# Differential attention of a decoder trunk: its first six units move between the k steps of the value projection

## The chip, the cores and the metric

The kernel runs on one core of one Trainium2 chip. The metric is the device time of one execution in microseconds (us). Three runs of the kernel before gave 727.69, 727.74 and 728.26 us; the median is 727.74 us.

## What is computed

A sequence of 256 tokens with 1024 channels goes through one layer of native sparse attention with a feed-forward block, then through one layer of differential attention with a feed-forward block, all in float32. The change lies in the differential layer. Cut to what matters:

```python
kv = rmsnorm(x, kv_norm_g) @ kv_w            # 1024 key columns, 1024 value columns
q  = rmsnorm(x, g) @ w_q                     # 1024 columns: 8 heads x 2 x 64
q, k = partial_rope(q), partial_rope(k)
s = einsum('bqhcd,bkhcd->bhcqk', q, k) / 8   # two score maps (c = 0, 1) of each head
p = masked_softmax(s, causal)
a = p[:, :, 0] - lam * p[:, :, 1]            # the difference of the two
o = einsum('bhqk,bkhd->bqhd', a, v)          # 8 heads of 128 value columns
x = x + (rmsnorm(o, subln_g) * (1 - lam_init)).reshape(B, S, 1024) @ w_out
```

There are 8 heads and two tiles of 128 queries. The kernel works on **units**: unit u holds one pair of heads (u // 2) and one query tile (u % 2). So there are eight units. An even unit has 128 keys in view and an odd one 256.

## The kernel before

Each engine runs its own program, written out by hand in `build`, in order; semaphores connect them. There is no scheduler: what stands ahead of an instruction in the same program is done first.

**Projections.** Keys, queries and values are six column groups g = 0 to 5 of 512 columns: 0 and 1 are keys, 2 and 3 queries, 4 and 5 values. The weights of a group arrive in two chunks of 1 MB, so there are twelve chunks c = 0 to 11 (`C_KV + c` in the code); the sync engine's queue loads chunk c when the staging slot of chunk c - 2 is free. A chunk c is split in two before TensorE uses it: ScalarE writes the high part (`split`, L867) as soon as chunk c - 2 has been used (`in_used`), and VectorE the rest (L1221). The first chunk of the attention's output projection is split in the same row, as the thirteenth: c = 12. TensorE then makes three products for each of 4 k steps and 2 token tiles, 24 products of 512 columns to a chunk (`project`, L389; `three`, L354). Two pairs of banks of the accumulator (`psA`, four banks) take the groups in turn. After a group's second chunk its sums are taken out: keys and queries by ScalarE with a rotary step on VectorE (L1242), values half by ScalarE (L1154) and half by VectorE (L1594).

**Transposes of keys and queries.** `dk_transposes` (L708) stands between the chunks of group 3 and `dq_transposes` (L720) between the chunks of group 4. They use the four free banks (`psT`, `psO`).

**The units.** All eight units stand behind the last value product. For each unit TensorE makes the scores (`diff_scores`, L743, into `psA`); VectorE takes the row maxima (L1458) and their negative (L1461); ScalarE the exponentials with their sums (`exps`, L1059); VectorE the reciprocals (L1465), the factor (L1618) and the difference of the two maps (L1622), in one function `mix_probs`; TensorE transposes it (`diff_transpose`, L760, into `psT`); VectorE copies it to `aT` (L1651); TensorE makes the products with the values (`diff_pv`, L771, into `psO`); VectorE scales them (`out_heads`, L1626) and ScalarE squares them for a norm per head (`head_squares`, L1175). Scores run two units ahead of the transposes, and value products one unit behind them.

**What follows.** GpSimd splits the thirteenth weight's successor, c = 13, by itself (L825, L829) from the last value product on. When the squares of units 0 to 3 are there, it makes the norms of the first four heads (L258 to L247) and scales them (L267); TensorE transposes the scaled heads (`heads_T`, L792) and starts the output projection (`out_project`).

Of the kernel before, what the change touches and what calls it, by code (L numbers as in the profile page):

```python
# [30 lines left out]
P = 128  # L31
# [83 lines left out]
def build(nc, a_x, a_cols, a_ident, a_mask, a_groups, a_phi, a_wo, a_ffn_in, a_ffn_out, a_kv, a_dq, a_do, a_final, a_out):  # L115
    with ExitStack() as ctx:
# [48 lines left out]
        aT = arena[:, 2048:3072].rearrange("p (s h b q) -> p s h b q", s=2, h=2, b=2)  # L165
# [184 lines left out]
        def _(pe_):  # L350
# [38 lines left out]
            def project(s0, h_hi, h_lo, out, width, k_tiles, h_waits=None, between=None):  # L389

                for half in range(2):
# [18 lines left out]
                    last.then_inc(sem["in_used"], 1)  # L410
# [309 lines left out]
            def dq_transposes():  # L720

                pe_.wait_ge(sem["rope_done"], 4 + 4)
                for i in range(4):
                    pe_.wait_ge(sem["dk_act"], i + 1)
                    pe_.wait_ge(sem["dk_dve"], i + 1)
                    for mi in range(2):
                        for t in range(TT):
                            last = pe_.transpose(free_banks[i][:, (mi * TT + t) * P:(mi * TT + t + 1) * P],
                                                 tokB[:, t, 2 * (2 * i + mi):2 * (2 * i + mi) + 2, :].rearrange("p h d -> p (h d)"), ident[:, :])
# [10 lines left out]
            pe_.wait_ge(sem["dq_act"], 2)  # L740
            pe_.wait_ge(sem["dq_dve"], 2)

            def diff_scores(u):  # L743
                hp, t = u // TT, u % TT
                nk = (t + 1) * P
                if u < 2:

                    pe_.wait_ge(sem["proj_act"], NG + 5 + u)
                    pe_.wait_ge(sem["proj_dve"], NG + 5 + u)
# [10 lines left out]
            def diff_transpose(u):  # L760

                t = u % TT
                pe_.wait_ge(sem["dmixed"], 2 * (u + 1))
                if u >= 2:
                    pe_.wait_ge(sem["dT_ready"], u - 1)
                for e in range(2):
                    for b in range(t + 1):
                        last = pe_.transpose(psT[:, u % 2, (e * 2 + b) * P:(e * 2 + b + 1) * P], probs[:, u % 2, e, 0, b * P:(b + 1) * P], ident[:, :])
                last.then_inc(sem["dT_bank"], 1)

            def diff_pv(u):  # L771
                hp, t = u // TT, u % TT
                pe_.wait_ge(sem["dT_ready"], u + 1)
                if u >= 2:
                    pe_.wait_ge(sem["do_ready"], 2 * (u - 1))
                for e in range(2):
                    h = 2 * hp + e
                    for b in range(t + 1):
                        last = mm(psO[:, u % 2, e * DV:(e + 1) * DV], aT[:, u % 2, e, b, :], vals[:, b, h * DV:(h + 1) * DV],
                                  start=b == 0, stop=b == t)  # L780
                last.then_inc(sem["do_bank"], 1)

            ND = DH // 2 * TT
# [70 lines left out]
        def _(act):  # L854
# [286 lines left out]
            act.wait_ge(sem["rstd"], 3)  # L1141
            for c in range(12):
                g = c // 2
                if c % 2:
                    act.wait_ge(sem["in_used"], C_KV + c + 1)
                    for t in range(TT):
                        bank = psA[:, 2 * (g % 2) + t, :]
                        r = rstd[:, t:t + 1]
                        if g < 4:
                            dst = tokA if g < 2 else tokB  # L1150
                            last = act.activation(dst[:, t, 8 * (g % 2):8 * (g % 2) + 8, :], bank.rearrange("p (h d) -> p h d", d=HD),
                                                  ACT.Copy, scale=r)
                        elif t == 1:
                            last = act.activation(vals[:, t, (g - 4) * 512:(g - 3) * 512], bank, ACT.Copy, scale=r)  # L1154
                    last.then_inc(sem["proj_act"], 1)
                if c == 6:
                    for i in range(4):
                        act.wait_ge(sem["dk_bank"], i + 1)
                        act.activation(keysT[0:64, 0, i * 512:(i + 1) * 512], free_banks[i][0:64, :], ACT.Copy).then_inc(sem["dk_act"], 1)
                    act.wait_ge(sem["lam_sum"], 2)  # L1160
                    act.activation(lame, lam2, ACT.Exp).then_inc(sem["lam_exp"], 1)
                if c == 8:

                    for i in range(0, 4, 2):
                        act.wait_ge(sem["dq_bank"], i + 1)
                        act.activation(qrT[:, 2 * i:2 * i + 2, :].rearrange("p m q -> p (m q)"), free_banks[i], ACT.Copy).then_inc(sem["dq_act"], 1)
                if c < 11:
                    split(C_KV + c + 2)

# [5 lines left out]
            def head_squares(u):  # L1175

                hp, t = u // TT, u % TT
                for e in range(2):
                    h = 2 * hp + e
                    act.wait_ge(sem["do_ready"], 2 * u + e + 1)  # L1180
                    act.activation(arena[:, 3072 + (2 * u + e) * P:3072 + (2 * u + e + 1) * P], o_tok[:, t, h, :], ACT.Square,
                                   accum_out=sq_sub[:, t * DH + h:t * DH + h + 1]).then_inc(sem["do_sq"], 1)
            exps(0, 0, "d", free_diff)
            exps(1, 1, "d", free_diff)
            for u in range(ND):
                if u + 2 < ND:
                    exps(u + 2, u % TT, "d", free_diff)
                if u >= 2:
                    head_squares(u - 2)
            head_squares(ND - 2)  # L1190
            head_squares(ND - 1)
# [20 lines left out]
        def _(dve):  # L1212
# [369 lines left out]
            for c in range(12):  # L1582
                g = c // 2
                if c % 2:
                    dve.wait_ge(sem["in_used"], C_KV + c + 1)
                    if g < 4:
                        dst = tokA if g < 2 else tokB
                        dve.wait_ge(sem["proj_act"], NG + g + 1)
                        dve.sem_inc(sem["proj_dve"], 1)
                        v8 = dst[:, :, 8 * (g % 2):8 * (g % 2) + 8, :]  # L1590
                        rope(v8, v8, 8)
                    else:
                        dve.wait_ge(sem["rstd"], 3)
                        dve.tensor_scalar(vals[:, 0, (g - 4) * 512:(g - 3) * 512], psA[:, 2 * (g % 2), :], rstd[:, 0:1], None, ALU.mult).then_inc(sem["proj_dve"], 1)  # L1594
                if c == 6:
                    for i in range(4):
                        dve.wait_ge(sem["dk_bank"], i + 1)
                        dve.tensor_copy(keysT[64:128, 1, i * 512:(i + 1) * 512], free_banks[i][64:128, :]).then_inc(sem["dk_dve"], 1)
                if c == 8:
                    for i in range(1, 4, 2):  # L1600
                        dve.wait_ge(sem["dq_bank"], i + 1)
                        dve.tensor_copy(qrT[:, 2 * i:2 * i + 2, :].rearrange("p m q -> p (m q)"), free_banks[i]).then_inc(sem["dq_dve"], 1)
                if c < 11:
                    split(C_KV + c + 2)
            dve.wait_ge(sem["lam_exp"], 1)
            dve.tensor_tensor(neg_lam, lame[:, 1:2], lame[:, 0:1], sub).then_inc(sem["lam_diff"], 1)
            dve.wait_ge(sem["lam_diff"], 1)
            dve.tensor_scalar(neg_lam, neg_lam, -LAM_INIT, None, ALU.add).then_inc(sem["lam_ready"], 1)
            dve.wait_ge(sem["lam_ready"], 1)
# [26 lines left out]
            maxima(0, 0, "d")  # L1636
            maxima(1, 1, "d")
            for u in range(ND):
                nb = u % TT + 1
                if u < ND - 1:  # L1640
                    mix_probs(u)
                if u + 2 < ND:
                    maxima(u + 2, u % TT, "d")
                if u == ND - 2:
                    mix_probs(ND - 1)
                if u >= 2:
                    out_heads(u - 2)
                dve.wait_ge(sem["dT_bank"], u + 1)
                if u >= 2:
                    dve.wait_ge(sem["do_bank"], u - 1)  # L1650
                dve.tensor_copy(aT[:, u % 2, :, 0:nb, :], psT[:, u % 2, :].rearrange("p (e b q) -> p e b q", e=2, b=2)[:, :, 0:nb, :]).then_inc(sem["dT_ready"], 1)  # L1651
# [109 lines left out]
```

## Time and profile before

| what | value |
|---|---|
| median of the timed runs | 727.74 us |
| span of the profiled execution, first to last instruction | 726.2 us |
| around the span, median less span | 1.5 us |
| TensorE busy over the span | 678.7 us (93%) |
| VectorE busy | 495.4 us (68%) |
| ScalarE busy | 396.3 us (55%) |
| GpSimd busy | 34.2 us (5%) |
| chain that ended last, share of TensorE | 79% |

The profile is of one execution. Its own time outside the trace isn't given apart from the timed runs, so the span of 726.2 us and the 1.5 us around it stand for it. The busy shares are of the whole span, which is mostly feed-forward work that the change does not touch; the stretch around the differential units is read by itself in the rows below, in us from the start of the span.

### The profile page before, as it was taken

To read this page: it belongs to the slowest core of one execution; us is meant where nothing else is said; L and a number is where in the kernel's file an instruction comes from. 1 tells how busy PE (TensorE), PEld (TensorE's weight loads), DVE (VectorE), ACT (ScalarE), POOL (GpSimd) and SP (SyncE) were. 2 spreads that over 40 slices of the span, in tenths; PEclk is the share of its full clock that TensorE was granted. 3 is DMA by queue.
4 is the path that set the end of the run, shared out by engine and by line. 5 is a ranking of instruction groups with operands and counts; after the bars stand their busy time and mean duration, and the time that the engine had idled before them with its cause. 6 is when DMAs were issued, how large, how long until landed. Compare 5 with 4: busy or idle time off the path is not lost.

```text
span 726.2 us, 11618 instructions
## 1 busy us (share of the span) xinstructions
PE 678.7 (93%) x4100; PEld 584.9 (81%) x4100; DVE 495.4 (68%) x926; ACT 396.3 (55%) x769; POOL 34.2 (5%) x61
## 2 busy tenths in 40 slices
PE   5999897999989999999999999887989999999995
PEld 4998555666889999999997788655889999999994
DVE  6387459685487777776668656687577777776675
ACT  5454325653485555555556455364585555555554
POOL 0200034000000000000000100302000000000000
PEclk9999999999999999999999999989999999999998
DMA  7465053000435554444551554420536554545521
GB/s 263 158 211 180 17 215 116 2 1 0 178 142 203 199 199 182 172 176 177 188 214 58 176 181 168 172 87 1 179 142 210 195 200 170 182 174 181 200 83 59
DMA packets 19614, 109.10 MB, mean 150 GB/s; under 512 B 2432, under 2 KB 2816, under 8 KB 10240
## 3 DMA queue, kind: packets, MB, share of 16 engines
q1 hardware_dynamic: 19584, 108.71, 41.7%
q8 instruction: 18, 0.29, 0.2%
q14 instruction: 12, 0.10, 0.0%
HBM read 107.65 MB, written 1.05 MB: 150 GB/s over the span
## 4 chain that ended last, share of the span: by engine, by line
PE 79%; DVE 11%; ACT 4%; DMA 2%; issue 1%; POOL 1%; SPq 0%; POOLq 0%; DVEq 0%; ACTq 0%
PE psA L356 11%; PE psA L357 11%; PE psA L358 11%; PE psT L452 6%; PE psO L454 6%; PE psO L452 6%; PE psO L453 6%; PE psT L454 6%; PE psT L453 6%; PE psO L613 2%; PE psA L585 2%; PE psO L637 2%; DVE win_lo L1221 2%; DMA stage<-in_w_group 2%; DVE stat L1458 1%
## 5 line engine op out<-in xcount | busy, mean ns | idle before, releaser
L1302 DVE TENSOR_TENSOR win_lo<-stage,win_hi 128x1024 fp32r<-128x1024 f32 x90 | 109.2, 1217 | 6.0 <-ACT win_hi L919 6.0
L1318 DVE SCALAR_TENSOR_TENSOR arena<-psO,prm,arena 128x255 f32<-128x255 f32 x84 | 40.1, 477 | 90.7 <-ACT arena L937 90.7
L919 ACT ACTIVATE win_hi<-stage 128x1024 fp32r<-128x1024 f32 x92 | 96.0, 1050 | 7.0 <-PE psA L358 6.4
L452 PE MATMUL psT<-hA_hi,win_hi 128*128 128x256 f32 x336 | 95.0, 283 | 1.7 <-DVE hA_lo L1237 1.7
L452 PE MATMUL psO<-hA_hi,win_hi 128*128 128x256 f32 x336 | 95.1, 283 | 0.0
L453 PE MATMUL psO<-hA_lo,win_hi 128*128 128x256 f32 x336 | 95.1, 283 | 0.0
L454 PE MATMUL psO<-hA_hi,win_lo 128*128 128x256 f32 x336 | 95.1, 283 | 0.0
L454 PE MATMUL psT<-hA_hi,win_lo 128*128 128x256 f32 x336 | 95.1, 283 | 0.0
L453 PE MATMUL psT<-hA_lo,win_hi 128*128 128x256 f32 x336 | 95.1, 283 | 0.0
L1221 DVE TENSOR_TENSOR win_lo<-stage,win_hi 128x1024 fp32r<-128x1024 f32 (+3 forms) x56 | 62.3, 1152 | 32.8 <-ACT win_hi L867 32.5
L937 ACT ACTIVATE arena<-psO,prm 128x256 f32<-128x256 f32 x42 | 23.7, 565 | 89.6 <-PE psO L454 89.6
L356 PE MATMUL psA<-wout_hi,act_hi 128*128 128x512 f32 x176 | 69.1, 393 | 0.2 <-DVE act_lo L1358 0.2
L357 PE MATMUL psA<-wout_lo,act_hi 128*128 128x512 f32 x176 | 69.0, 392 | 0.0
L358 PE MATMUL psA<-wout_hi,act_lo 128*128 128x512 f32 x176 | 68.5, 389 | 0.0
L867 ACT ACTIVATE win_hi<-stage 128x1024 fp32r<-128x1024 f32 (+3 forms) x54 | 51.2, 998 | 29.4 <-PE psA L358 12.8
L452 PEld LDWEIGHTS psT<-hA_hi,win_hi 128*128 128x128 f32 x336 | 64.3, 191 | 3.6 <-issue 2.1
L356 PE MATMUL psA<-win_hi,hA_hi 128*128 128x512 f32 (+3 forms) x160 | 61.2, 383 | 6.1 <-DVE win_lo L1221 5.5
L453 PEld LDWEIGHTS psT<-hA_lo,win_hi 128*128 128x128 f32 x336 | 64.3, 191 | 1.5
L452 PEld LDWEIGHTS psO<-hA_hi,win_hi 128*128 128x128 f32 x336 | 64.5, 192 | 0.0
L453 PEld LDWEIGHTS psO<-hA_lo,win_hi 128*128 128x128 f32 x336 | 64.5, 192 | 0.0
L454 PEld LDWEIGHTS psO<-hA_hi,win_lo 128*128 128x128 f32 x336 | 64.5, 192 | 0.0
L454 PEld LDWEIGHTS psT<-hA_hi,win_lo 128*128 128x128 f32 x336 | 64.3, 191 | 0.0
(244 smaller groups left out, 1385.7 us busy)
## 6 DMA issues: line engine op xcount, KB each, us to landing
stage<-in_w_ffn_in SPq DMA_DIRECT2D x44, 1024.0 KB, 5.5
stage_out<-in_w_ffn_out SPq DMA_DIRECT2D x44, 516.0 KB, 3.5
stage<-in_w_kv SPq DMA_DIRECT2D x8, 1024.0 KB, 4.8
stage<-in_w_group SPq DMA_DIRECT2D x5, 1024.0 KB, 5.1
stage<-in_w_phi SPq DMA_DIRECT2D x4, 1024.0 KB, 4.9
stage<-in_w_nsa_out SPq DMA_DIRECT2D x4, 1024.0 KB, 4.9
stage<-in_w_dq SPq DMA_DIRECT2D x4, 1024.0 KB, 4.9
stage<-in_w_dout SPq DMA_DIRECT2D x4, 1024.0 KB, 4.8
```

Source lines behind the costliest of these rows:

```text
L356: mm(out, xh, wh, start=start, stop=False)
L357: mm(out, xh, wl, start=False, stop=False)
L358: return mm(out, xl, wh, start=False, stop=stop)
L452: mm(o, win_hi[:, slot, cs], hA_hi[:, k, :], start=k == 0, stop=False)
L453: mm(o, win_hi[:, slot, cs], hA_lo[:, k, :], start=False, stop=False)
L454: last = mm(o, win_lo[:, slot, cs], hA_hi[:, k, :], start=False, stop=k == KT - 1)
L867: act.activation(win_hi[:, s % 2, cs], stage[:, n % 2, cs], ACT.Copy).then_inc(sem["in_hi"], 1)
L919: act.activation(win_hi[:, slot, h * W // 2:(h + 1) * W // 2], stage[:, slot, h * W // 2:(h + 1) * W // 2], ACT.Copy).then_inc(sem["in_hi" ...
L937: act.activation(conv[:, b, g, :], (psT, psO)[g][:, b, 0:S], ACT.Identity, bias=prm[:, b, 4 * g + 3:4 * g + 4], scale=prm[:, b, 4 * g + 2: ...
L1221: last = dve.tensor_tensor(win_lo[:, s % 2, cs], stage[:, n % 2, cs], win_hi[:, s % 2, cs].bitcast(F32), sub)
L1302: last = dve.tensor_tensor(win_lo[:, slot, cs], stage[:, slot, cs], win_hi[:, slot, cs].bitcast(F32), sub)
L1318: dve.scalar_tensor_tensor(conv[:, b, g, k:S], (psT, psO)[g][:, b, 0:S - k], prm[:, b, 4 * g + 2 - k:4 * g + 3 - k], conv[:, b, g, k:S], A ...
```

## The change

Six of the eight units' scores, and four units' softmax and transposes, are moved ahead into the value projection.

- `project` takes a table `after_k` of what TensorE does behind a k step of a group. The groups 4 and 5 get such a table (`during`).
- The key transposes move from group 3 to group 2. The query transposes are cut in two: banks 0 and 1 between the chunks of group 3, banks 2 and 3 behind the first chunk of group 4. All of them now use the two banks of `psT`.
- The value groups 4 and 5 accumulate in `psO`, both in the same two banks, so that `psA` is free for scores. Group 5 therefore waits until group 4's sums have been taken out.
- The transposed differences of all units get their own room (`diff_aT`), and the value products stand in one block behind the projection, two units to a step for the first six.
- On ScalarE and VectorE a chunk's `split` now comes first in each turn of the loop over chunks, and the units' work stands behind it: maxima of unit 0 in turn 7, of unit 1 in turn 8, and so on. GpSimd and the sync queue keep their programs.

The core of the diff (left out: the moved but unchanged helper functions and comments):

```diff
@@ project
-            def project(s0, h_hi, h_lo, out, width, k_tiles, h_waits=None, between=None):
+            def project(s0, h_hi, h_lo, out, width, k_tiles, h_waits=None, between=None, after_k={}):
...
-                    last.then_inc(sem["in_used"], 1)
+                        if k == k_tiles - 1:
+                            last.then_inc(sem["in_used"], 1)
+                        if kk in after_k:
+                            after_k[kk]()
@@ TensorE, differential layer
-            for g in range(6):
-                if g >= 2:
-                    pe_.wait_ge(sem["proj_act"], NG + g - 1)
-                    pe_.wait_ge(sem["proj_dve"], NG + g - 1)
-                hh, hl = (hB_hi, hB_lo) if g in (2, 3) else (hA_hi, hA_lo)
-                project(C_KV + 2 * g, hh, hl, [psA[:, 2 * (g % 2) + t, :] for t in range(TT)], 512, 4,
-                        {0: 2 * KT, 2: 3 * KT}.get(g), {3: dk_transposes, 4: dq_transposes}.get(g))
...
-            diff_scores(0)
-            diff_scores(1)
-            for u in range(ND):
-                if u + 2 < ND:
-                    diff_scores(u + 2)
-                diff_transpose(u)
-                if u >= 1:
-                    diff_pv(u - 1)
+            during = {4: {1: only_scores(1), 3: lambda: dq_transposes((2, 3)), 4: only_scores(2), 5: only_T(0), 7: scores_T(3, 1)},
+                      5: {1: only_scores(4), 3: only_T(2), 5: scores_T(5, 3)}}
+            for g in range(6):
...
+                if g == 4:
+                    diff_scores(0)
+                if g == 5:
+
+                    pe_.wait_ge(sem["proj_act"], NG + 5)
+                    pe_.wait_ge(sem["proj_dve"], NG + 5)
+                hh, hl = (hB_hi, hB_lo) if g in (2, 3) else (hA_hi, hA_lo)
+                out = [(psA[:, 2 * (g % 2) + t, :] if g < 4 else psO[:, t, :]) for t in range(TT)]
+                project(C_KV + 2 * g, hh, hl, out, 512, 4, {0: 2 * KT, 2: 3 * KT}.get(g),
+                        {2: dk_transposes, 3: lambda: dq_transposes((0, 1))}.get(g), during.get(g, {}))
+            for u in range(4, 8):
+                if u + 2 < 8:
+                    diff_scores(u + 2)
+                diff_transpose(u)
+                diff_pv(2 * u - 8)
+                if u < 7:
+                    diff_pv(2 * u - 7)
@@ ScalarE, loop over chunks c
+                if c < 11:
+                    split(C_KV + c + 2)
...
+                if 7 <= c < 11:
+
+                    exps(c - 7, (c - 7) % TT, "d", free_diff)
...
+            for u in range(4, ND):
+                exps(u, u % TT, "d", free_diff)
+                if u >= 6:
+                    head_squares(2 * u - 12)
+                    head_squares(2 * u - 11)
+            for u in range(4, ND):
+                head_squares(u)
@@ VectorE, loop over chunks c
+                if c < 11:
+                    split(C_KV + c + 2)
...
+                if c == 8:
...
+                    maxima(1, 1, "d")
+                    mix_probs(0)
+                if c == 9:
+                    copy_aT(0)
+                    maxima(2, 0, "d")
+                    mix_probs(1)
+                if c == 10:
+                    copy_aT(1)
+                    maxima(3, 1, "d")
+                    mix_probs(2)
+                    copy_aT(2)
+                    maxima(4, 0, "d")
+                    mix_probs(3)
+            copy_aT(3)
+            maxima(5, 1, "d")
+            for u in range(4, ND):
+                mix_probs(u)
+                if u + 2 < ND:
+                    maxima(u + 2, u % TT, "d")
+                copy_aT(u)
+                if u >= 5:
+                    out_heads(2 * u - 10)
+                    out_heads(2 * u - 9)
```

Three places of the order show it. TensorE before, the seam between chunks 10 and 11 (`win_hi`, `win_lo` are the two parts of the weights; `in_hi` and `in_lo` say that a chunk's parts are written):

```order
L356 MATMUL psA<-win_hi,hA_hi 128x512
L357 MATMUL psA<-win_lo,hA_hi 128x512
L358 MATMUL psA<-win_hi,hA_lo 128x512
L356 MATMUL psA<-win_hi,hA_hi 128x512 [waits in_lo,in_hi]
L357 MATMUL psA<-win_lo,hA_hi 128x512
```

Chunk 11 follows chunk 10 with nothing between. TensorE after, from the middle of chunk 10 to the same seam (`keysT`, `qrT`: scores; `psT<-ident,arena`: the transposes of a unit, which wait for its difference `dmixed`):

```order
L757 MATMUL psA<-keysT,qrT 128x2x128 [waits dprobs,dsmax,dq_act]
L758 MATMUL psA<-cmask,identb 128x2x128
L757 MATMUL psA<-keysT,qrT 128x2x128
L758 MATMUL psA<-cmask,identb 128x2x128
L358 MATMUL psO<-win_hi,hA_hi 128x512
...
L360 MATMUL psO<-win_hi,hA_lo 128x512
L772 MATMUL psT<-ident,arena 128x128 [waits dT_ready,dmixed]
L772 MATMUL psT<-ident,arena 128x128
L358 MATMUL psO<-win_hi,hA_hi 128x512 [waits in_lo,in_hi]
```

The scores of unit 4 stand in the middle of chunk 10, and the transposes of unit 2 between chunk 10 and chunk 11. VectorE after, turn 10 of the loop over chunks, from the split of c = 12 to the difference of unit 2 (L1640 copies unit 1's transposed difference, L1487 and L1490 are the maxima of unit 3):

```order
L1250 TENSOR_TENSOR win_lo<-stage,win_hi 128x1024 [waits in_hi] x2
L1640 COPY arena<-psT 128x512 [waits dT_bank]
L1487 TENSOR_REDUCE stat<-psA 128x4 [waits dscores]
L1490 TENSOR_SCALAR stat<-stat 128x4 [waits dsmax]
L1494 RECIPROCAL stat<-stat 128x4 [waits dprobs]
L1619 SCALAR_TENSOR_TENSOR stat<-stat 128x2 [waits drecip]
L1623 SCALAR_TENSOR_TENSOR arena<-arena,stat 128x128 [waits dfactor]
L1623 SCALAR_TENSOR_TENSOR arena<-arena,stat 128x128
```

In the kernel before, the split is followed there by taking out the last value group; the units' instructions come behind that.

## Rows read from the trace of the kernel before

**Rows 1.** Busy time by stretch (core 0; us, busy and count of each engine, TensorE clock, DMA share, GB/s).

```profile
441.80:465.50 23.70, 23.69 (x113) 19.82 (x114) 12.83 (x15) 10.61 (x13) 0.00 (x0) 1.00 0.54 184
465.50:503.30 37.80, 27.25 (x130) 17.99 (x128) 30.54 (x78) 20.82 (x99) 11.78 (x20) 0.86 0.18 67
```

**Rows 2.** Timeline of PE (start us, duration us, engine, line, operation, idle before).

```profile
465.26 0.39 PE L358 MATMUL psA<-win_hi,hA_lo 128*128 128x512 f32 x1
465.49 0.59 PE L756 MATMUL psA<-keysT,qrT 128*128 128x256 f32 x2
...
466.58 1.10 PE L756 MATMUL psA<-keysT,qrT 128*128 128x512 f32 x2
...
471.81 1.19 PE L756 MATMUL psA<-keysT,qrT 128*128 128x256 f32 x2 [3.05 <-ACT arena L1059]
...
482.56 1.02 PE L756 MATMUL psA<-keysT,qrT 128*128 128x512 f32 x2
...
484.50 0.60 PE L768 MATMUL psT<-ident,arena 128*128 128x128 f32 x4
```

**Rows 3.** Timelines of DVE and ACT behind the ends of chunks 9 and 10.

```profile
454.81 0.75 DVE L1594 TENSOR_SCALAR vals<-psA,stat 128x512 f32<-128x512 f32 x1 [1.98 <-PE psA L358]
456.48 2.36 DVE L1221 TENSOR_TENSOR win_lo<-stage,win_hi 128x1024 fp32r<-128x1024 f32 x2 [0.92 <-ACT win_hi L867]
...
460.25 2.01 ACT L867 ACTIVATE win_hi<-stage 128x1024 fp32r<-128x1024 f32 x2 [2.85 <-PE psA L358]
...
461.34 2.36 DVE L1221 TENSOR_TENSOR win_lo<-stage,win_hi 128x1024 fp32r<-128x1024 f32 x2 [2.50 <-ACT win_hi L867]
```

**Rows 4.** Timeline of DVE, work of the units in the block.

```profile
480.72 0.62 DVE L1622 SCALAR_TENSOR_TENSOR arena<-arena,stat 128x128 f32<-128x128 f32 x2
481.25 0.68 DVE L1458 TENSOR_REDUCE stat<-psA 128x4 f32<-128x512 f32 x1
...
482.05 0.60 DVE L1629 TENSOR_SCALAR tokB<-psO,stat 128x128 f32<-128x128 f32 x2
482.57 0.41 DVE L1651 COPY arena<-psT 128x256 f32<-128x256 f32 x1
482.90 0.17 DVE L1465 RECIPROCAL stat<-stat 128x4 f32<-128x4 f32 x1
...
483.36 0.88 DVE L1622 SCALAR_TENSOR_TENSOR arena<-arena,stat 128x256 f32<-128x256 f32 x2
484.70 1.23 DVE L1458 TENSOR_REDUCE stat<-psA 128x4 f32<-128x1024 f32 x1 [0.46 <-PE psA L757]
...
486.56 0.68 DVE L1651 COPY arena<-psT 128x512 f32<-128x512 f32 x1
```

**Rows 5.** Costliest lines of ACT, 465.4 to 503.2 (busy us, mean ns, idle before).

```profile
L1181 ACT ACTIVATE arena<-tokB 128x128 f32<-128x128 f32 x16 | 4.8, 308 | 3.1 <-DVE tokB L1629 3.1
```

**Rows 6.** Timelines of POOL, DVE and PE: a subtraction beside VectorE, the norms' chain.

```profile
467.76 4.64 POOL L829 TENSOR_TENSOR win_lo<-stage,win_hi 128x1024 fp32r<-128x1024 f32 x2
...
467.77 2.35 DVE L1461 TENSOR_SCALAR stat<-stat 128x4 f32<-128x4 f32 x1
...
495.65 0.38 POOL L258 TENSOR_SCALAR stat<-stat 128x8 f32<-128x8 f32 x1 [23.25 <-ACT arena L1181]
...
501.01 0.66 PE L797 MATMUL psT<-ident,tokB 128*128 128x128 f32 x4 [0.69 <-POOL tokB L267]
...
503.28 0.47 PE L356 MATMUL psA<-win_hi,hB_hi 128*128 128x512 f32 x1 [0.61 <-issue]
```

**Rows 7.** Busy time by stretch of 1 us (columns as in the first group).

```profile
470.00:471.00 1.00, 0.00 (x0) 0.00 (x0) 1.00 (x2) 0.84 (x5) 1.00 (x2) 0.95 0.00 0
...
477.00:478.00 1.00, 1.00 (x2) 0.15 (x1) 0.00 (x0) 0.00 (x0) 0.00 (x0) 0.64 0.92 377
...
494.00:495.00 1.00, 0.00 (x0) 0.00 (x0) 0.93 (x5) 1.00 (x6) 0.00 (x0) 0.90 0.00 0
...
498.00:499.00 1.00, 0.82 (x6) 0.63 (x5) 0.80 (x2) 0.68 (x4) 0.73 (x4) 0.90 0.00 0
```

More of the change, by code:

```diff
@@ L164, in build @@
         pT = arena[:, 2048:6144].rearrange("p (s t h q) -> p s t h q", s=2, t=4, h=4)
-        aT = arena[:, 2048:3072].rearrange("p (s h b q) -> p s h b q", s=2, h=2, b=2)
+        diff_aT = [arena[:, a:a + 256 * (t + 1)].rearrange("p (h b q) -> p h b q", h=2, b=t + 1)
+                   for hp in range(DH // 2) for t, a in enumerate((2048 + hp * 768, 2304 + hp * 768))]
+        head_sq = qT[:, :, :].rearrange("p m q -> p (m q)")
         conv = arena[:, 0:1024].rearrange("p (s g q) -> p s g q", s=2, g=2)
@@ L765, in diff_transpose @@
                     pe_.wait_ge(sem["dT_ready"], u - 1)
+                else:
+                    pe_.wait_ge(sem[("dq_act", "dq_dve")[u]], 2)
                 for e in range(2):
@@ L775, in diff_pv @@
                     pe_.wait_ge(sem["do_ready"], 2 * (u - 1))
+                else:
+                    pe_.wait_ge(sem["proj_act"], NG + 6)
+                    pe_.wait_ge(sem["proj_dve"], NG + 6)
                 for e in range(2):
@@ L1140, in _ @@
             h_hi(hB_hi, O_AG + KT, 2, 2 * KT)
[L1141 to L1168, printed above, removed]
             def free_diff(u):
@@ L1180, in head_squares @@
                     act.wait_ge(sem["do_ready"], 2 * u + e + 1)
-                    act.activation(arena[:, 3072 + (2 * u + e) * P:3072 + (2 * u + e + 1) * P], o_tok[:, t, h, :], ACT.Square,
+                    act.activation(head_sq[:, (2 * u + e) * P:(2 * u + e + 1) * P], o_tok[:, t, h, :], ACT.Square,
                                    accum_out=sq_sub[:, t * DH + h:t * DH + h + 1]).then_inc(sem["do_sq"], 1)
[L1183 to L1189, printed above, removed]
@@ L1581, in _ @@
             h_lo(hB_lo, hB_hi, O_AG + KT)
[L1582 to L1609, printed above, removed]
             ND = DH // 2 * TT
@@ L1635, in heads_lo, with copy_aT @@
                                          hB_hi[:, 2 * b:2 * b + 2, :].rearrange("p m q -> p (m q)").bitcast(F32), ALU.mult, sub).then_inc(sem["oT_lo"], 1)
-            maxima(0, 0, "d")
-            maxima(1, 1, "d")
-            for u in range(ND):
+            def copy_aT(u):
                 nb = u % TT + 1
-                if u < ND - 1:
-                    mix_probs(u)
+                dve.wait_ge(sem["dT_bank"], u + 1)
+                dve.tensor_copy(diff_aT[u], psT[:, u % 2, :].rearrange("p (e b q) -> p e b q", e=2, b=2)[:, :, 0:nb, :]).then_inc(sem["dT_ready"], 1)
@@ new lines, in _ @@
+            for c in range(12):
+                g = c // 2
+                if c % 2:
+                    dve.wait_ge(sem["in_used"], C_KV + c + 1)
+                    if g < 4:
+                        dst = tokA if g < 2 else tokB
+                        dve.wait_ge(sem["proj_act"], NG + g + 1)
+                        dve.sem_inc(sem["proj_dve"], 1)
+                        v8 = dst[:, :, 8 * (g % 2):8 * (g % 2) + 8, :]
+                        rope(v8, v8, 8)
+                    else:
+                        dve.wait_ge(sem["rstd"], 3)
+                        dve.tensor_scalar(vals[:, 0, (g - 4) * 512:(g - 3) * 512], psO[:, 0, :], rstd[:, 0:1], None, ALU.mult).then_inc(sem["proj_dve"], 1)
+                if c < 11:
+                    split(C_KV + c + 2)
+                if c == 4:
+                    for i in range(4):
+                        dve.wait_ge(sem["dk_bank"], i + 1)
+                        dve.tensor_copy(keysT[64:128, 1, i * 512:(i + 1) * 512], free_banks[i][64:128, :]).then_inc(sem["dk_dve"], 1)
+                if c in (6, 8):
+                    i = c - 5
+                    dve.wait_ge(sem["dq_bank"], i + 1)
+                    dve.tensor_copy(qrT[:, 2 * i:2 * i + 2, :].rearrange("p m q -> p (m q)"), psT[:, 1, :]).then_inc(sem["dq_dve"], 1)
+                if c == 7:
+                    dve.wait_ge(sem["lam_exp"], 1)
+                    dve.tensor_tensor(neg_lam, lame[:, 1:2], lame[:, 0:1], sub).then_inc(sem["lam_diff"], 1)
+                    maxima(0, 0, "d")
+                    dve.wait_ge(sem["lam_diff"], 1)
+                    dve.tensor_scalar(neg_lam, neg_lam, -LAM_INIT, None, ALU.add).then_inc(sem["lam_ready"], 1)
+                if c == 8:
+                    dve.wait_ge(sem["lam_ready"], 1)
+                    maxima(1, 1, "d")
[11 more added lines that the diff above has]
+                    mix_probs(3)
```

69 lines of the change are left out of this document (47 added, 22 removed).

## The prediction

> **What bounds the kernel now.** I first read the busy time by stretch [rows 1]. While the value projection runs (441.8 to 465.5) TensorE is busy without a gap, 23.69 of 23.70 us, and VectorE and ScalarE for only 12.83 and 10.61. Behind it, from 465.5 to the first product of the output projection at 503.3, VectorE is the fullest engine (30.54 of 37.80) and TensorE has gaps. The chain of waits agrees: it runs along TensorE through the projections, and then goes back and forth between VectorE's maxima and differences, TensorE's scores and ScalarE's exponentials. So the units' work is a stretch of 37.8 us paced by VectorE, beside a stretch of 23.7 us paced by TensorE in which VectorE has 10.9 us to spare. The change lays one over the other. What decides is not the spare time but the order: TensorE does its work in order, so a transpose that stands between two k steps and waits for VectorE holds back every product behind it.
>
> **What moves into the value projection.** TensorE gets six score groups. An even unit's takes 1.09 us (465.49 to 466.58), an odd one's 1.94 (482.56 to 484.50) [rows 2]: 3 x 1.09 + 3 x 1.94 = 9.1 us. Four transposes take 0.60 us, the next operation starting about 0.16 before the end (a product of 0.39 is followed after 0.23) [rows 2], so 0.44 for an odd unit and half of it for an even one: 1.3 us together. The key and query transposes are as many as before; half of the query ones go ahead of this stretch, at no net cost, and they were on TensorE's path before too. That makes 10.4 us of moved work.
>
> Then the waits. VectorE's turn begins with the split of a chunk's weights, which needs ScalarE's high part, which needs the chunk in the same slot to be used up. Behind chunk 10 the high part starts at 460.25 and VectorE ends at 461.34 + 2.36 = 463.70: 3.45 us after the chunk [rows 3]. Behind chunk 9 VectorE first takes out the values; it ends at 458.84, 4.03 us after 454.81 [rows 3]. The pieces that follow in the turn [rows 4]: maxima with their negative 0.80 (481.25 to 482.05) for an even unit, and 1.23 + 0.12 = 1.35 for an odd one; a difference 0.46 + 0.62 = 1.08 or 0.46 + 0.88 = 1.34, its reciprocal and factor (482.90 to 483.36) included; a copy 0.33 (482.57 to 482.90) or 0.60 to 0.68. A k step is 6 products of 0.23, 1.38.
>
> - Transpose of unit 0 (inside chunk 9): 3.45 + 0.68 (a query copy) + 1.35 + 1.08 = 6.6 us after chunk 8; TensorE fills 0.9 (eight transposes) + 1.38 + 1.09 + 1.38 = 4.7 of it. Held 1.8.
> - Transpose of unit 1 (behind chunk 9): 4.03 + 0.33 + 0.80 + 1.34 = 6.5 us after the chunk, of which unit 3's scores fill 1.94. Held 4.6.
> - Transpose of unit 2 (behind chunk 10): 3.45 + 0.60 + 1.35 + 1.08 = 6.5 us, and nothing stands before it on TensorE. Held 6.5.
> - Transpose of unit 3 (inside chunk 11): VectorE needs about 0.4 + 0.33 + 0.80 + 1.34 = 2.9 us from the transpose of unit 2; two k steps and unit 5's scores give TensorE 4.7. Not held, and the exponentials of unit 3 that those scores want have over 4 us.
>
> The holds are 12.9 us. Queued behind them are chunks 10 and 11, and the split of c = 12 and all later softmax work, which wait for these chunks in turn. The stretch grows by 10.4 + 12.9 = 23.3 us. The sync queue's loads ask for slots that come free later and are wanted later still; with a DMA share of 0.54 in this stretch [rows 1] I cost them at nothing. If that cover failed, a late load would add to the holds.
>
> **What is left behind the last value product.** I follow VectorE, in us after that product. Values 0.2 + 0.7, copy of unit 3 0.6, reduction of unit 5 1.23: 2.7. The negative of the maxima then meets GpSimd's subtraction, as today: it took 2.35 us, until 470.12, the middle of the two subtractions of 467.76 to 472.40 [rows 6]; 470.12 is 4.6 after the product. Difference of unit 4: 5.7. Maxima of unit 6, the negative perhaps held to the second subtraction's end at 6.9; copy 7.3; difference of unit 5 8.6. Unit 7's scores start on TensorE at about 7.2, after the transpose of unit 4 and twelve value products, which I take at the transposes' 0.11 each, and end at 9.2; reduction 10.5; copy 11.2; heads of units 0 and 1 12.3 (0.52 each unit, 482.05 to 482.57 [rows 4]); difference of unit 6 13.4; its transpose and copy 14.2; heads of units 2 and 3 15.3. The squares (0.31 each [rows 5]) end at 15.9. From there GpSimd's norms to the first head transposes take 501.01 - 495.65 = 5.4 us, and these to the first output product 503.28 - 501.01 = 2.3 [rows 6]: 23.6. The block shrinks from 37.8 by 14.2.
>
> At full clock the sum is 23.3 - 14.2 = +9.1 us.
>
> **The clock.** The granted clock of 470 to 471 is 0.95 and of 477 to 478 0.64 [rows 7]: the lower of the two levels, 1.2 instead of 2.4 GHz, stood from about 470.9 to 477.7. Before it TensorE had been idle, 3.05 us until 471.81 [rows 2]. It then worked 5.9 us at half speed, a loss of 2.9. A second fall, in 494 to 495 and back in 498 to 499 (0.90 each), stood 3.4 us, a loss of at most 1.7. The value projection has none today. The holds of 4.6 and 6.5 us are longer than that idle time, and what follows them are dense products on the path. I take 2.9 for each, and for the block 2.9, which is the 4.6 of both falls cut to its length (23.6 of 37.8). That is 8.7; bounds are 0 and twice that. The loss in the old block is already inside its 37.8.
>
> The sum is 9.1 + 8.7 = +17.8. The profiled span is 726.2; with the 1.5 us around it, which makes it the median of the runs, I predict 745.5 us.
>
> **Rivals.**
> - *The clock holds.* The waits come as worked out, but TensorE keeps its higher level through the value projection, and perhaps through the block. For it: today's block keeps the higher level most of the time (mean 0.86) with TensorE busy only 27.25 of 37.80 us [rows 1]. Against it: two of the holds are longer than the idle time that cost it today. Then +9.1 to +12.0: 736.8 to 739.7 us.
> - *Differences held too.* The subtraction of 2.35 us [rows 6] held an operation with one input from the buffer. If it holds differences as well, that of unit 4 ends only behind the second subtraction, at 6.9 + 0.6 instead of 5.7: about +1.7, 747.2 us. The Trainium skill, SBUF — State Buffer, section "SBUF: two separate sides", says that a VectorE operation with two inputs from the buffer and a GpSimd operation that reads it shut each other out, whichever starts first keeping the ports for its whole length; by that rule this rival would hold. No difference meets a subtraction in this trace, since the first ones start after 472.4, so I leave it a rival.
> - *The overlap works: faster.* If VectorE reached the differences of units 1 and 2 before TensorE reached their transposes, only 10.4 us would be added for 14.2 saved: -3.8, 723.9 us. For it speaks VectorE's idle 10.9 us, about what four units cost it. Against it: in the order, the split that waits for the end of the chunk stands ahead of the difference, and the transpose right behind the chunk. It decides once the three holds come to under 3.8 us together instead of 12.9.
>
> **How the numbers follow.** The forecast has 0.60, the clock that holds 0.20, the held differences 0.15, the faster case 0.05. About 0.2% (1.5 us) is what a measurement of this kernel can tell from no change. Only the faster case lies below that, so faster gets its 0.05; between it and the others lies little, which gets 0.01 of theirs, and slower has 0.94. The range goes from the clock that holds, 737, to 752: the forecast with three quarters more loss from the clock, which also takes in the held differences.
>
> **What would show it.** In the profile after: TensorE idle some 6 us before the transposes between chunks 10 and 11 and 4 to 5 before those behind chunk 9, both ended by VectorE's difference; VectorE idle while it waits for ScalarE's high part of c = 12; granted clock 0.5 in and after these holds; some 24 to 27 us from the last value product to the first output product. Wrong would be a value stretch under 34 us, or transposes that wait for nothing.

## The result, and the profile after

The changed kernel takes 745.14 us, median of 4 runs (741.99 to 748.5), against 727.72 for the kernel before; the ratio is 1.024, 95% interval 1.0217 to 1.0264. The change costs 17.4 us; 17.8 were forecast. The profiled execution took 741.99 us (span 740.2); it is the fastest of the four, at a mean granted clock of 0.982 where the others have 0.975 to 0.977.

The part of the program ahead of the key and value projections is the same code in every kernel here, but its end lies between 392.11 and 395.75 us in the profiled executions. So the traces are compared from there on, in stretches that are read from the starts of products:

| kernel | to chunk 8 | value stretch | block | sum | time (median, us) | ratio to before (95%) |
|---|---|---|---|---|---|---|
| before | 47.25 | 23.68 | 37.79 | 108.72 | 727.72 | |
| after | 48.62 | 49.39 | 27.42 | 125.43 | 745.14 | 1.0217 to 1.0264 |
| differences ahead of the splits | 48.58 | 35.52 | 29.86 | 113.96 | 731.11 | 1.002 to 1.0065 |
| only unit 2 ahead | 48.58 | 41.88 | 29.76 | 120.22 | 738.33 | 1.0126 to 1.0184 |
| holds filled | 48.55 | 45.81 | 29.65 | 124.01 | 740.72 | 1.0149 to 1.0195 |
| holds and block filled | 48.58 | 45.85 | 25.69 | 120.12 | 739.56 | 1.0121 to 1.0168 |
| GpSimd's split late | 48.57 | 49.96 | 23.39 | 121.92 | 741.48 | 1.0161 to 1.0204 |
| no split on GpSimd | 48.55 | 49.90 | 24.22 | 122.67 | 739.99 | 1.0136 to 1.0184 |
| before, no split on GpSimd | 47.22 | 23.68 | 34.01 | 104.91 | 725.20 | 0.9936 to 0.9976 |
| ahead, no split on GpSimd | 48.62 | 35.54 | 25.74 | 109.90 | 726.86 | 0.9972 to 1.0008 |
| all ahead | 48.57 | 32.96 | 19.30 | 100.83 | 721.68 | 0.9872 to 0.9925 |
| all ahead, filled | 48.59 | 33.01 | 19.26 | 100.86 | 719.70 | 0.9847 to 0.9895 |

"To chunk 8" runs from the first product of the projections to the first of chunk 8, the value stretch from there to the last value product (0.23 us after its start, the spacing of such products), the block from there to the first output product. The sum grew by 125.43 - 108.72 = 16.7 us. The stretches are of one execution each and the times are medians of several: taken against before, sum and time differ by up to 2.3 us (holds filled: 15.3 and 13.0), so a difference of 1 or 2 us between two kernels is not told by a sum alone.

These are the two stretches of after, by windows that follow them within 0.2 us; [rows 1] are those of before. Columns as there: busy time and count of PE, PEld, DVE, ACT and POOL, the granted clock, DMA share, GB/s.

```profile
440.73:490.28 49.55, 36.77 (x148) 26.61 (x146) 22.69 (x45) 16.32 (x43) 0.00 (x0) 0.90 0.25 89
490.28:517.54 27.26, 14.46 (x80) 11.06 (x81) 19.98 (x46) 13.72 (x67) 11.67 (x20) 0.87 0.16 59
```

The value stretch, where TensorE had no gap before, now has it busy for 36.8 of 49.6 us, at a mean clock of 0.90. TensorE's timeline in after shows where (start, duration, operation, idle before and who ended it; the transposes of line 772 are those of [rows 2]):

```profile
440.73 0.48 PE L358 MATMUL psO<-win_hi,hA_hi 128*128 128x512 f32 x1
...
454.90 0.44 PE L772 MATMUL psT<-ident,arena 128*128 128x128 f32 x2 [1.74 <-DVE arena L1623]
...
464.59 1.12 PE L772 MATMUL psT<-ident,arena 128*128 128x128 f32 x4 [4.57 <-DVE arena L1623]
...
479.67 0.69 PE L772 MATMUL psT<-ident,arena 128*128 128x128 f32 x2 [6.46 <-DVE arena L1623]
...
489.89 0.39 PE L360 MATMUL psO<-win_hi,hA_lo 128*128 128x512 f32 x1
...
517.54 0.47 PE L358 MATMUL psA<-win_hi,hB_hi 128*128 128x512 f32 x1 [0.61 <-issue]
```

Three transposes wait for VectorE's difference: unit 0 for 1.74 us, unit 1 for 4.57, unit 2 for 6.46. VectorE is late there because it stood still before: its work on a unit stands behind the split, which waits for the end of a chunk. The first three rows answer the splits of [rows 3], the others the held negative of [rows 6]:

```profile
458.12 0.75 DVE L1654 TENSOR_SCALAR vals<-psO,stat 128x512 f32<-128x512 f32 x1 [3.28 <-PE psO L360]
459.78 2.36 DVE L1250 TENSOR_TENSOR win_lo<-stage,win_hi 128x1024 fp32r<-128x1024 f32 x2 [0.92 <-ACT win_hi L894]
...
474.33 2.36 DVE L1250 TENSOR_TENSOR win_lo<-stage,win_hi 128x1024 fp32r<-128x1024 f32 x2 [9.80 <-ACT win_hi L894]
...
492.83 1.92 DVE L1490 TENSOR_SCALAR stat<-stat 128x4 f32<-128x4 f32 x1
494.66 0.16 DVE L1494 RECIPROCAL stat<-stat 128x4 f32<-128x4 f32 x1
494.86 2.18 DVE L1619 SCALAR_TENSOR_TENSOR stat<-stat 128x2 f32<-128x2 f32 x1
497.07 0.61 DVE L1623 SCALAR_TENSOR_TENSOR arena<-arena,stat 128x128 f32<-128x128 f32 x2
```

Ahead of unit 1's transpose VectorE waits 3.28 us for the end of chunk 9, takes out the values, and then waits 0.92 us for ScalarE's high part. In the third row it waits 9.80 us for the high part of c = 12, which waits for chunk 10 to end, which stands behind the held transpose of unit 1. In the two long holds themselves it is at work, from 459.78 and from 474.33 on. Of the four rows of the block the first three stand beside GpSimd's two subtractions:

```profile
492.38 4.64 POOL L856 TENSOR_TENSOR win_lo<-stage,win_hi 128x1024 fp32r<-128x1024 f32 x2
```

The granted clock (windows of 1 us; [rows 7] are those of before) falls in the two long holds and again in the block:

```profile
464.00:465.00 1.00, 0.41 (x2) 0.42 (x3) 0.53 (x2) 0.82 (x6) 0.00 (x0) 0.56 0.90 377
467.00:468.00 1.00, 1.00 (x4) 0.81 (x4) 0.00 (x0) 0.00 (x0) 0.00 (x0) 0.74 0.00 0
479.00:480.00 1.00, 0.33 (x2) 0.33 (x3) 0.61 (x2) 1.00 (x6) 0.00 (x0) 0.50 1.06 451
485.00:486.00 1.00, 1.00 (x5) 0.43 (x4) 0.00 (x0) 0.00 (x0) 0.00 (x0) 1.00 0.00 0
495.00:496.00 1.00, 0.00 (x0) 0.00 (x0) 1.00 (x1) 1.00 (x5) 1.00 (x1) 0.50 0.00 0
501.00:502.00 1.00, 1.00 (x2) 0.23 (x2) 0.00 (x0) 0.00 (x0) 0.00 (x0) 0.67 0.91 356
```

### The profile page after: what moved, and what is told of

The parts are those of the page before. It is cut to its first block, busy times and chain, and to the rows that moved or that the text cites. A ratio compares the mean times of both kernels' runs of the same rounds, so it can differ in the third digit from the quotient of the medians.

```text
span 740.2 us, 11616 instructions
## 1 busy us (share of the span) xinstructions
PE 679.1 (92%) x4100; PEld 585.6 (79%) x4100; DVE 493.8 (67%) x926; ACT 395.7 (53%) x769; POOL 34.2 (5%) x61
## 4 chain that ended last, share of the span: by engine, by line
PE 81%; DVE 10%; ACT 4%; issue 2%; DMA 1%; POOL 1%; SPq 0%; POOLq 0%; DVEq 0%; ACTq 0%
PE psA L358 11%; PE psA L359 11%; PE psA L360 11%; PE psT L457 5%; PE psO L459 5%; PE psO L458 5%; PE psO L457 5%; PE psT L459 5%; PE psT L458 5%; PE psO L618 2%; PE psO L642 2%; PE psA L590 2%; DVE win_lo L1250 2%; DVE stat L1487 1%; PE psO L358 1%
## 5 line engine op out<-in xcount | busy, mean ns | idle before, releaser
L358 PE MATMUL psA<-win_hi,hA_hi 128*128 128x512 f32 (+3 forms) x128 | 48.7, 380 | 5.0 <-DVE win_lo L1250 4.4
```

Of the source, the lines that this page charges most:

```text
L358: mm(out, xh, wh, start=start, stop=False)
```

## The experiments

My theory was that three things make the time: transposes that wait for differences behind splits, the lower clock that these waits leave behind, and a block that VectorE paces and GpSimd's subtractions lengthen. The rivals were that the waits only move when they are taken away, and that the clock falls whatever TensorE does.

### The holds

*Differences ahead of the splits.* Nothing is added; VectorE's work on a unit stands before the wait for the end of a chunk instead of behind the split that follows.

```diff
# VectorE
-                if c == 9:
+                if c == 8:
                     copy_aT(0); maxima(2, 0, "d"); mix_probs(1)
-                if c == 10:
+                if c == 9:
                     copy_aT(1); maxima(3, 1, "d"); mix_probs(2)
+                if c == 10:
                     copy_aT(2); maxima(4, 0, "d"); mix_probs(3)
# ScalarE, ahead of split(C_KV + 12)
+                if c == 10:
+                    exps(3, 1, "d", free_diff)
...
-                if 7 <= c < 11:
+                if 7 <= c < 10:
```

> The changed kernel with VectorE's unit work one place earlier: copy of unit 0, maxima of unit 2 and difference of unit 1 stand before the wait for the end of chunk 9 instead of behind the split after it, and copy 1, maxima 3 and difference 2 before the wait for chunk 10; ScalarE's exponentials of unit 3 stand before its high part of c = 12. Theory (the holds cost the time): TensorE's holds of 4.57 and 6.46 us go, and with them the low clock behind each (about 3.8 us): 745.1 - 11.0 - 3.8 = about 730 us, value stretch of about 34 to 36 us. Rival (the holds only move: the split that is now late holds the chunks behind it, or the block takes back what is won): less than 5 us won, 740 us or more.

Measured: 731.11 us. TensorE's timeline has no wait left before the transposes of units 1 and 2; those of units 0 and 3 keep 1.75 and 1.00 us:

```profile
456.39 0.44 PE L772 MATMUL psT<-ident,arena 128*128 128x128 f32 x2 [1.75 <-DVE arena L1625]
...
461.36 0.60 PE L772 MATMUL psT<-ident,arena 128*128 128x128 f32 x4
...
468.39 0.38 PE L772 MATMUL psT<-ident,arena 128*128 128x128 f32 x2
...
474.48 0.66 PE L772 MATMUL psT<-ident,arena 128*128 128x128 f32 x4 [1.00 <-DVE arena L1625]
```

The value stretch shortens by 13.9 us, and the clock in it is 1.00. The block lengthens by 2.4, with a mean clock of 0.77 instead of 0.87. So the rival holds for a small part.

*Only unit 2 ahead*: the second half of the same diff (from `-  if c == 10`) with the same lines on ScalarE.

> Only the second of the two holds is taken away (copy 1, maxima 3 and difference 2 before the wait for chunk 10, exponentials of unit 3 before the high part of c = 12); the hold of 4.57 us before the transpose of unit 1 stays. Theory: 6.46 us and the 2.8 us of low clock behind that hold go, about 736 us, and the two holds add up: what this wins and what is left add to what the first run wins. Rival (the holds only move): 740 us or more, as there.

Measured: 738.33 us, 2 more than expected. The value stretch wins 7.5 us and the block gives 2.3 back; the other hold still stands:

```profile
464.89 0.65 PE L772 MATMUL psT<-ident,arena 128*128 128x128 f32 x4 [4.57 <-DVE arena L1625]
...
473.56 0.38 PE L772 MATMUL psT<-ident,arena 128*128 128x128 f32 x2
```

In the value stretch the two holds add: 7.5 for the second, 6.4 more for the first. Together they are the 13.9, of which 11.0 is waiting.

### The clock

*Holds filled.* Products of data that is there anyway go into the bank of the coming transpose, which overwrites them, so the result is the same.

```diff
 def diff_transpose(u):
...
-    pe_.wait_ge(sem["dmixed"], 2 * (u + 1))
...  (the wait for the bank of the transpose to be free)
+    for i in range({1: 18, 2: 26}.get(u, 0)):
+        mm(psT[:, u % 2, :], hA_hi[:, i % 2, 0:P], hA_hi[:, 2:4, :]..., start=True, stop=True)
+    pe_.wait_ge(sem["dmixed"], 2 * (u + 1))
```

> The changed kernel with products whose result is overwritten put into the two holds: 18 of 128x512 before the wait of the transpose of unit 1 (4.1 us of 4.57) and 26 before that of unit 2 (6.0 of 6.46). The waits stay as long as they are; only TensorE's idling in them goes. Theory (idling costs the clock, beside the wait itself): the granted clock stays 1.00 through the value projection and about 4 us go, 741 us. Rival 1 (the clock falls from another cause, or falls later instead): no change, 745. Rival 2 (the added products delay the transposes or the chunks behind them): slower than 745.

Measured: 740.72 us. Value stretch 45.81 instead of 49.39, with the holds as long as before: 3.6 us of the stretch were the clock alone. In this profiled execution (744.41 us, the median being 740.72) the block was 2.2 us longer, its clock low from 491 to 502 and again from 505 to 508.

*Holds and block filled*: besides, 9 such products before the scores of unit 6, 15 before the transpose of unit 4 and 9 before the value product of unit 2.

```diff
+    fill({1: 18, 2: 26, 4: 15}.get(u, 0), psT[:, u % 2, :])  # fill: the loop of the last diff
+    pe_.wait_ge(sem["dmixed"], 2 * (u + 1))
...
+                if u == 4:  # ahead of diff_scores(6); the same at u == 5, ahead of diff_pv(2), with 5 for 3
+                    pe_.wait_ge(sem["dT_ready"], 3)
+                    fill(9, psT[:, 0, :])
```

> The changed kernel with the overwritten products in its two long holds, as before, and in the first waits of the block too: 9 before the scores of unit 6 (a wait of 2.27 us), 15 before the transpose of unit 4 (3.88) and 9 before the value product of unit 2 (2.29). Theory (idling costs the clock; with the holds alone filled the value projection won 3.6 us in its profile and the block gave 2.2 back, since its own waits let the clock fall): the granted clock stays 1.00 to the norms of the heads, the block takes 25 to 26 us instead of 29.9, and the time is about 737 us. Rival (the clock falls somewhere anyway and the sum stays): 740 to 741, as with the holds alone filled.

Measured: 739.56 us, between the two forecasts. Windows of this kernel by value stretch and block:

```profile
444.33:490.34 46.01, 43.15 (x193) 32.29 (x192) 22.69 (x45) 16.32 (x43) 0.00 (x0) 1.00 0.27 96
490.34:515.87 25.53, 20.15 (x113) 15.18 (x113) 19.98 (x46) 13.76 (x67) 11.75 (x20) 1.00 0.17 62
```

The clock is 1.00 in both, VectorE, ScalarE and GpSimd do the same work in the same time, and only TensorE's idling is gone. The sum of stretches is 125.43 - 120.12 = 5.3 us shorter than after's, and the time 5.6. That the clock falls from another cause is refuted. The last value product and unit 7's scores stand here:

```profile
489.95 0.39 PE L360 MATMUL psO<-win_hi,hA_lo 128*128 128x512 f32 x1
...
499.50 1.02 PE L757 MATMUL psA<-keysT,qrT 128*128 128x512 f32 x2
```

Whether the block's fill won anything over the holds' fill the times don't tell: their intervals overlap.

### GpSimd's split

*GpSimd's split late.*

```diff
 # GpSimd
-            split(C_DO + 1)
             heads_rstd(pool, 0, "sub0_step", "sub0_rstd", fused=False)
             ...
             scale_heads(pool, 1, "sub0_scaled")
+            split(C_DO + 1)
```

> The changed kernel with GpSimd's split of the weights of c = 13 behind its work on the heads instead of before it. Theory (VectorE's negative of the maxima of unit 5, 1.92 us, and its factor of unit 4, 2.18 us, are held by GpSimd's two subtractions, and both stand on the chain of the block): the negative takes 0.17 and the factor 0.22, the stretch from the last value product to the first output product shortens by about 3.7 us to 24, 741 us. Rival (VectorE waits there for something else, as the exponentials or the scores, or the subtractions now hold VectorE's work on the heads as long): less than 1.5 us won, 744 to 747 us.

Measured: 741.48 us. In VectorE's timeline of this kernel negative and factor are short, and the block takes 23.39 us instead of 27.42:

```profile
494.25 0.17 DVE L1489 TENSOR_SCALAR stat<-stat 128x4 f32<-128x4 f32 x1
...
494.53 0.22 DVE L1618 SCALAR_TENSOR_TENSOR stat<-stat 128x2 f32<-128x2 f32 x1
...
514.08 0.75 DVE L1634 SCALAR_TENSOR_TENSOR hB_lo<-psT,cols,hB_hi 128x512 fp32r<-128x512 f32 x1 [1.64 <-ACT hB_hi L1226]
514.75 0.85 DVE L260 TENSOR_SCALAR stat<-stat 128x8 f32<-128x8 f32 x1
515.63 2.33 DVE L232 TENSOR_SCALAR stat<-stat 128x8 int32<-128x8 int32 x1
518.00 2.31 DVE L236 SCALAR_TENSOR_TENSOR stat<-stat 128x8 f32<-128x8 f32 x1
```

But the last rows stand beside GpSimd's cast (513.55, 2.02 us) and subtractions (515.54, 4.74 us), which now meet the second norm of the heads: three operations of 0.17 take 0.85, 2.33 and 2.31. TensorE then waits for the scaled heads:

```profile
522.68 1.12 PE L824 MATMUL psO<-ident,tokB 128*128 128x128 f32 x4 [2.03 <-DVE tokB L269]
```

From the first output product to the end this kernel takes 741.5 - 514.93 = 226.6 us, against 740.2 - 517.54 = 222.7. So theory and rival each hold in part: the block wins 4.0 us, and the later stretch gives 3.9 back in this trace, which is of an execution of 743.28 us; the medians differ by 3.7.

*No split on GpSimd*: the line that the last diff moves goes to two other engines.

```diff
 # ScalarE, behind the squares of units 0 to 3
+            split(C_DO + 1)
             for u in range(4, ND):
                 head_squares(u)
 # VectorE
             scale_heads(dve, 3, "sub1_scaled")
+            split(C_DO + 1)
```

> The changed kernel with the split of c = 13 taken from GpSimd altogether: ScalarE makes its high part after the squares of units 0 to 3, VectorE its low part behind its second scaling of the heads. Theory (GpSimd's subtractions hold VectorE wherever they meet operations that need the buffer): as with the late split the negative and the factor are not held (about 4 us less in the block, 23.5 us from the last value product to the first output product), and now the heads' second norm is not held either, which cost 2.03 us before its transposes with the late split: about 739 to 740 us. Rival (the 2.4 us of subtraction on VectorE, or ScalarE's 2.0, come onto the path): 742 us or more.

Measured: 739.99 us, block 24.22, and 741.0 - 517.43 = 223.6 us behind it: the second hold is gone. Its time and the late split's are too close to tell apart.

*Before, no split on GpSimd*: the same two lines in the kernel before.

> The kernel before, with only the split of c = 13 taken from GpSimd in the same way (ScalarE ahead of the squares of unit 6, VectorE behind its second scaling). It tells what of the fastest version is the change's and what is this split's. Theory: of the holds of before only the 2.35 us of one negative goes, which stands on the chain, and with it some of the low clock: 724 to 726 us. Rival: that negative is hidden and nothing changes, 727.7.

Measured: 725.20 us, and a block 3.8 us shorter. The 2.35 us of [rows 6] were on the path of before: TensorE's wait of 3.05 us in [rows 2] is down to 0.66.

```profile
470.54 0.67 PE L756 MATMUL psA<-keysT,qrT 128*128 128x256 f32 x2 [0.66 <-ACT arena L1057]
```

The first of the two falls of the clock [rows 7] is gone as well (the block's mean clock is 0.95 instead of 0.86), so the 3.8 us hold both, and this run does not part them.

### All together

*Ahead, no split on GpSimd*: the diff of the first experiment and that of the split in one kernel.

> The first run (differences ahead of the splits) and the split of c = 13 off GpSimd together. Theory: the two add, 731.1 - 5 = 726 us, about the kernel before. Rival (they overlap, as the block's low clock stays in both): 729 us or more.

Measured: 726.86 us; the two gains add. But this is no faster than the kernel before without that split (725.20). With the holds gone, laying six units over the projection by itself wins nothing: value stretch and start grow by 35.54 + 48.62 - 23.68 - 47.22 = 13.3 us, the block shrinks by 34.01 - 25.74 = 8.3. (By these traces it costs 5.0 us, by the medians 1.7; both say that nothing is won.)

*All ahead*: besides, VectorE does more before it waits for the last chunk, two transposes stand one k step later, and the heads of the first units come earlier.

```diff
# VectorE, ahead of the wait for the end of chunk 11 (ScalarE: exps(4) likewise)
+                if c == 11:
+                    copy_aT(3); maxima(5, 1, "d"); mix_probs(4)
# TensorE
-  4: {..., 5: only_T(0), ...}, 5: {..., 5: scores_T(5, 3)}
+  4: {..., 6: only_T(0), ...}, 5: {..., 5: only_scores(5), 6: only_T(3)}
# VectorE, the block
+  maxima(6); copy_aT(4); mix_probs(5); out_heads(0); out_heads(1); maxima(7); copy_aT(5)
+  out_heads(2); out_heads(3); mix_probs(6); copy_aT(6); mix_probs(7); copy_aT(7); out_heads(4 to 7)
```

> All that the runs point to, on the changed kernel: differences ahead of the splits as in the first run, the split of c = 13 off GpSimd, and besides copy 3, maxima 5, exponentials 4 and difference 4 ahead of the last chunk's end, the transposes of units 0 and 3 one k step later, and the heads of units 0 to 3 earlier in the block. Theory (in-order waits decide, and VectorE is idle 7.4 us ahead of the end of the last chunk in the changed kernel): no hold over 1 us in the value projection, the block about 6 us shorter than the 23.5 of the kernel without GpSimd's split, 720 to 724 us, faster than the kernel before. Rival (the low clock of the block stays and eats it): 726 to 729, no faster than before.

Measured: 721.68 us, 1.0% faster than the kernel before (0.75 to 1.28%). Windows of its value stretch and block:

```profile
444.13:477.26 33.13, 32.74 (x149) 24.21 (x148) 23.89 (x47) 17.73 (x51) 0.00 (x0) 1.00 0.38 132
477.26:496.39 19.13, 13.13 (x80) 10.22 (x80) 14.85 (x45) 14.30 (x61) 5.20 (x16) 0.91 0.00 1
```

TensorE is busy 32.74 of 33.13 us again. The block has 14.85 us of VectorE's work left instead of the 19.98 of after, of which 3.7 were the two held operations, and takes 19.3 us.

*All ahead, filled*: overwritten products in three waits of that block.

```diff
+                fill({6: 10}.get(u, 0), psT[:, u % 2, :])  # ahead of the transpose's wait
...
+                if u >= 6:  # ahead of the value products of units 4 and 6
+                    fill(5, psA[:, 0, :])
```

> The fastest version with overwritten products in the waits of its block: 10 before the transpose of unit 6 (a wait of 2.36 us) and 5 each before the value products of units 4 and 6 (1.39 and less). Its granted clock falls to 0.5 at about 493, where value products of 1.5 take 2.18 us and the heads' transposes 1.91 instead of about 1.1. Theory: the clock stays up and 1 to 2 us go, 720 us. Rival (what the low clock touches there is hidden behind GpSimd's norm, or the fall only moves into the output projection): no change, 721.7 or slightly more.

Measured: 719.70 us, with a granted clock of 1.00 in both stretches, yet block and sum are the same to 0.04 us (19.26 and 19.30). The rival holds: the low clock there cost the block nothing that can be seen. The 2 us between the medians don't come from the block, and the intervals overlap.

## Why the prediction was right, and where it was not

Direction and size came out (17.4 us for 17.8), but two terms were off, in opposite directions, so that the two numbers lie so close is in part luck. The kernel with holds and block filled separates the terms, since its clock is 1.00.

- *Moved work and holds, +23.3.* Right. At full clock the way to the last value product grew by 48.58 + 45.85 - 47.25 - 23.68 = 23.5 us. The holds were worked out as 1.8, 4.6, 6.5 and none; the trace has 1.74, 4.57, 6.46 and none. That their waiting is on the path is shown by taking them away. No wait of the stretch is ended by a load, so the sync queue cost nothing, as assumed.
- *The block, -14.2.* Too much: at full clock it shrank by 37.79 - 25.69 = 12.1, and with the low clock it took 27.4 us where 24 to 27 were named as the sign. The step that failed is the difference of unit 4 at 5.7 us after the last product; in the trace of after it ends at 7.6. Unit 7's scores stand behind its transpose on TensorE; at full clock they begin at 499.50 - 490.18 = 9.3 instead of 7.2, 2.1 us late, and so is the block's end (25.7 instead of 23.6). The negative was held by GpSimd's first subtraction as worked out, but the factor that comes before the difference was then held by the second, 2.18 us instead of 0.22. That is the rival of the held differences, to which I gave 0.15; only the operation is another: a factor of 128x2 and not the difference itself. Its price was set at 1.7 and was 2.0. The Trainium skill, SBUF — State Buffer, section "Who interferes with whom", says that a VectorE instruction with two inputs in the buffer contends with a GpSimd instruction that reads it. The factor, which reads two, agrees (2.18 us for 0.22); I should have followed each operation of the chain by it.
- *The clock, +8.7.* Too much: filling the waits wins 5.3 us, 3.5 in the value stretch (expected 5.8) and 1.7 in the block (expected 2.9). The places were right. The price per hold was taken from the one fall of before, 5.9 us of work at half speed; behind the hold of unit 1 the clock was back within 467 to 468, some 3 us after the products began, and behind that of unit 2 before 485. The 5.3 is the difference of two profiled executions; the medians of these two kernels differ by 5.6. The rival in which the clock holds is refuted by the windows; its times, 736.8 to 739.7, are those of the kernel whose clock was kept up by force, 739.56.
- *Faster, the overlap works.* It was said to decide where the three holds fall below 3.8 us. With 2.75 us of holds left (1.75 of unit 0, and 1.00 of unit 3 that is new) the kernel was still 0.2 to 0.65% slower than before, since the factor's hold and the block's clock had been left out of the 723.9. The transposes were the largest reason, not the only one.

Net, +23.5 - 12.1 + 5.3 = 16.7 us in the traces: an error of 2.1 one way and one of 3.4 the other, which cancel in part.

Not settled is why the block's clock is lower once the holds are gone or filled (0.77 for 0.87); the runs show only that the block won nothing from the shorter stretch ahead of it.

## What to carry to other kernels

Work laid between the steps of a dense loop costs its waits besides its instructions (here 12.8 us of waits, and of the 23.5 at full clock 10.7 are left for the instructions): follow the engine that feeds it, in its own order, and put that work ahead of the wait for the loop's next step. Price a wait on TensorE as its length plus, where they are on the path, the products that then run at the lower clock. And before moving a chain beside a GpSimd operation, follow each small VectorE operation of it, as one of 0.2 us can last until the GpSimd operation it meets ends.

## What the runs showed of the hardware

- Operations of VectorE on a few numbers lasted until the GpSimd operation beside them ended, and one could start between two: beside two subtractions of 2.3 us the negative lasted 1.92 and the factor 2.18 (0.17 and 0.22 alone), with a reciprocal of 0.16 between; later one of 0.17 took 0.85 beside a cast, and two took 2.33 and 2.31 beside subtractions. One of 0.75 us that read one tensor from the buffer and one from the accumulation banks ran unheld beside that cast (514.08).
- Products whose result is thrown away kept the granted clock at 1.00 through waits of 4.6 and 6.5 us, and were worth 4 to 6 us there; in the fastest kernel they were worth nothing in the block (19.26 us for 19.30). The Trainium skill, TensorE: Matmul & The Clock Gate, section "HAM oscillation — how this bites in real kernels", tells of a kernel whose clock falls in each wait between tiles. The holds of 4.57 and 6.46 us agree; that of 1.74 left the clock at 1.00.
